# Feature tiles projected in pairs with seven half products, and their sums on VectorE

### What is the reference?

```python
h = rmsnorm(x, norm1_w) * (1.0 + scale1) + shift1        # 640 tokens x 1024
proj = h @ w_in
z, xBC, dt_raw, v = jnp.split(proj, [D_SSD, D_SSD + CONV_DIM, D_SSD + CONV_DIM + 2 * N_HEADS], axis=-1)
xBC = jax.nn.silu(centred_depthwise_conv(xBC, conv_w, conv_b))   # 12 tiles of 128 features
...
u = pool_mixer(v, pool_w, pool_scale, grid)                      # 8 tiles of 128 features
```

### What was edited?

Two feature tiles are now made together. Their weights (256 features by 1024) and the tokens (1024 by 640) are both cut into two by two blocks, and seven products of 128 features, 512 inputs and 320 tokens take the place of eight (Strassen's scheme, in Winograd's form). The four token sums are made once, by VectorE, in the space of `xs`, and are copied by a DMA into `zf` before pair 7, when `xs` is needed. For each pair VectorE makes four weight sums and adds three results out of PSUM, and ScalarE copies four. ScalarE also takes every second block of the modulation and the copies of turned tiles, which VectorE made before. The convolutions of pair p are done during pair p+1.

```diff
+def pair_orders():
+    pe, act = [], []
+    for p in range(NPAIR):
+        pe += [("P1", p)] + ([("P4", p - 1)] if p else []) + [(n, p) for n in ("P2", "P5", "P6", "P3", "P7")]
+        act += [("p1", p)] + ([("c21", p - 1)] if p else []) + [("p5", p), ("u2", p)]
+    pe, act = pe + [("P4", NPAIR - 1)], act + [("c21", NPAIR - 1)]
+    return {x: i + 1 for i, x in enumerate(pe)}, {x: i + 1 for i, x in enumerate(act)}
...
+        def operands(name, p):
+            t = turned[p >= 7]
+            return {"P1": (wblock(p, 0, 0), tokens(0, 0)), "P2": (wblock(p, 0, 1), tokens(1, 0)),
+                    "P5": (half_sums[0], t[0]), "P6": (half_sums[1], t[1]),
+                    "P3": (wblock(p, 0, 0), tokens(1, 1)), "P7": (wblock(p, 1, 0), t[2]),
+                    "P4": (wblock(p, 1, 1), t[3])}[name]
...
@@ TensorE
-                for lo, hi, o in ((0, CTX, psb[q + 1][:, 0:CTX]), (CTX, TOK, psb[q][:, :])):
-                    mm = pe.matmul(o, w[:, k, (f % 4) * P:(f % 4 + 1) * P], hT[:, k, lo:hi],
-                                   start=(k == 0), stop=(k == KT - 1))
...
+            def product(name, p, ks=range(4)):
...
+                elif name == "P5":
+                    pe.wait_ge(s_ws, weight_sums_at(p))
...
+                    if p == 7:
+                        pe.wait_ge(s_ads, 32 * AG + 16)
...
+                elif name == "P6":
+                    pe.wait_ge(s_pc, COPIED["p1", p])
...
+                elif name == "P3":
+                    pe.wait_ge(s_pc, COPIED["p5", p])
+                    pe.wait_ge(s_ws, last_sum_at(p))
+                elif name == "P7":
+                    pe.wait_ge(s_pc, COPIED["u2", p])
...
+                elif name == "P4":
+                    pe.wait_ge(s_sum, 3 * p + 3)
...
+                for k in ks:
+                    mm = pe.matmul(pair_bank(p, bank), w[:, k, :], t[:, k, :],
+                                   start=(k == 0 and name in ("P1", "P2", "P5")),
+                                   stop=(k == 3 and name in ("P4", "P2", "P3")), skip_group_check=True)
...
+            for p in range(NPAIR):
+                if p == 0:
+                    for k in range(KT):
+                        pe.wait_ge((s_hs, s_mod)[k % 2], k // 2 + 1 + k % 2)
+                        product(("P1", "P2")[k // 4], 0, [k % 4])
+                    dt_rows()
+                else:
+                    product("P1", p)
+                    product("P4", p - 1)
+                    product("P2", p)
+                product("P5", p)
+                if p == 1:
+                    cumulate()
+                if 2 * p in ADA_AT:
+                    ada_late(ADA_AT.index(2 * p))
+                product("P6", p)
+                if p == 0:
+                    dt_columns()
+                product("P3", p)
+                if 2 * p + 1 in ADA_AT:
+                    ada_late(ADA_AT.index(2 * p + 1))
+                if p == 5:
+                    turn_conv(0)
+                elif p >= 7:
+                    turn_conv(2 * p - 12)
+                product("P7", p)
+                if p == 5:
+                    turn_conv(1)
+                elif p >= 7:
+                    turn_conv(2 * p - 11)
+            product("P4", NPAIR - 1)
...
@@ ScalarE
+            for k in range(1, KT, 2):
+                for c, lo, hi in ((0, 0, CTX), (1, CTX, TOK)):
+                    i = 2 * k + c
+                    ins = act.activation(hT[:, k, lo:hi], hT[:, k, lo:hi], ACT.Identity, scale=modA[:, i:i + 1],
+                                         bias=modB[:, i:i + 1])
+                ins.then_inc(s_mod, 1)
...
+                act.dma_start(zf, xsf).then_inc(s_ads, 16)
+            def copy_pair(name, p):
...
+                act.wait_ge(s_fm, MADE[made, p])
+                if p > NVP and name in ("p1", "p5"):
+                    act.wait_ge(s_conv, 2 * (p - NVP - 1) + (1 if name == "p1" else 2))
+                for out, lo, hi in pieces(p, fh, th):
+                    ins = act.activation(out, pair_bank(p, bank)[:, lo:hi], ACT.Copy)
+                ins.then_inc(s_pc, 1)
...
@@ GpSimd
-                pool.wait_ge(s_vr, f + 1)
+                pool.wait_ge(s_sum, 3 * (f // 2) + 2 + f % 2)
+                pool.wait_ge(s_pc, COPIED["c21" if f % 2 else "u2", f // 2])
...
-            pool.wait_ge(s_adr, NQ)
+            pool.wait_ge(s_fm, MADE["P6", NPAIR - 1])
             pool.dma_start(gT_pw, w_pool.rearrange("p (g k m) -> p g k m", g=4, k=2)).then_inc(s_pw, 16)
...
@@ VectorE
+            def weight_sums(p):
...
+                    dve.wait_ge(s_fm, MADE["P6", p - 1])
+                a11, a21, a22 = wblock(p, 0, 0), wblock(p, 1, 0), wblock(p, 1, 1)
+                step(tt(half_sums[0], a21, a22, ALU.add))
+                tt(half_sums[1], half_sums[0], a11, ALU.subtract)
+                tt(a21, a11, a21, ALU.subtract).then_inc(s_ws, 1)
+            def last_weight_sum(p):
+                dve.wait_ge(s_fm, MADE["P1", p])
+                dve.wait_ge(s_ws, weight_sums_at(p))
+                tt(wblock(p, 0, 0), wblock(p, 0, 1), half_sums[1], ALU.subtract).then_inc(s_ws, 1)
+            def sum_pair(name, p):
...
+                dve.wait_ge(s_fm, MADE[made, p])
+                dve.wait_ge(s_pc, COPIED[copied, p])
+                for out, lo, hi in pieces(p, fh, th):
+                    ins = tt(out, out, pair_bank(p, bank)[:, lo:hi], ALU.add)
+                ins.then_inc(s_sum, 1)
...
+            dve.wait_ge(s_hs, KT // 2)
+            weight_sums(0)
...
+            sum_pair("C11", 0)
+            dve.wait_ge(s_dtr, 3)
...
+            weight_sums(1)
...
+            sum_pair("C12", 0)
+            dve.wait_ge(s_soft, 5)
...
+            ts(a_, a_, -1.0, None, ALU.mult).then_inc(s_a, 1)
+            sum_pair("C22", 0)
+            for p in range(1, NPAIR):
+                if p > NVP:
+                    convolve(2 * (p - NVP - 1))
+                last_weight_sum(p)
+                if p > NVP:
+                    convolve(2 * (p - NVP - 1) + 1)
+                sum_pair("C11", p)
...
+                if 2 * p in ADA_AT:
+                    ada_rows_out(ADA_AT.index(2 * p))
+                if p + 1 < NPAIR:
+                    weight_sums(p + 1)
+                sum_pair("C12", p)
...
+                if 2 * p + 1 in ADA_AT:
+                    ada_rows_out(ADA_AT.index(2 * p + 1))
+                sum_pair("C22", p)
+            convolve(CONVF - 2)
+            convolve(CONVF - 1)
```

More of the change, by code:

```diff
@@ L114, with weight_sums_at, last_sum_at @@
 INV_ALL = 4 * TOK
+NPAIR, NVP = 10, 4
+TH = TOK // 2
+def pair_orders():
[5 more added lines that the diff above has]
+    return {x: i + 1 for i, x in enumerate(pe)}, {x: i + 1 for i, x in enumerate(act)}
+MADE, COPIED = pair_orders()
+SUMMED_UP = {"T1": 2, "T2": 3, "T3": 5, "T4": 6}
+def weight_sums_at(p):
+    return 1 if p == 0 else 5 + 2 * p
+def last_sum_at(p):
+    return 4 if p == 0 else 6 + 2 * p
 class Steps:
@@ L196, in trunk_kernel @@
         dtrow = ex[:, 1300:1300 + TOK]
+        half_sums = [gT[:, :, :, :].rearrange("p j g n -> p (j g n)")[:, 256 + i * 512:768 + i * 512].rearrange(
+            "p (k c) -> p k c", k=4) for i in range(2)]
         wdt = gT[:, 0, :, :].rearrange("p a b -> p (a b)")
@@ L205, in trunk_kernel, with wblock, tokens, pair_bank @@
         btf = btok[:, :, :].rearrange("p j n -> p (j n)")
+        xsf = xs[:, :, :].rearrange("p j d -> p (j d)")
+        turned = [[t[:, i * 4 * TH:(i + 1) * 4 * TH].rearrange("p (k t) -> p k t", k=4) for i in range(4)]
+                  for t in (xsf, zf)]
+        def wblock(p, fh, kh):
+            w = ring[:, (3 + p // 2) % RING, :].rearrange("p (k c) -> p k c", k=KT)
+            c = (2 * (p % 2) + fh) * P
+            return w[:, 4 * kh:4 * kh + 4, c:c + P]
+        def tokens(kh, th):
+            return hT[:, 4 * kh:4 * kh + 4, th * TH:(th + 1) * TH]
+        def operands(name, p):
[4 more added lines that the diff above has]
+                    "P4": (wblock(p, 1, 1), t[3])}[name]
+        def pair_bank(p, i):
+            return psb[2 + 3 * (p % 2) + i][:, 0:TH]
+        def pieces(p, fh, th):
+            f = 2 * p + fh
+            if p < NVP:
+                return [(uT[:, f, th * TH:(th + 1) * TH], 0, TH)]
+            if th:
+                return [(xpad[fh][:, 132 + TH - CTX:132 + LAT], 0, TH)]
+            return [(xpad[fh][:, 1:1 + CTX], 0, CTX), (xpad[fh][:, 132:132 + TH - CTX], CTX, TH)]
         silc = btf[:, 0:KT * AR].rearrange("p (k r) -> p k r", r=AR)
@@ L289, in trunk_kernel @@
         s_dec = sem("decays_ready")
-        s_fm = sem("feature_tiles_projected")
-        s_pad = sem("conv_inputs_copied")
+        s_fm = sem("pair_products")
+        s_pc = sem("pair_products_copied")
+        s_sum = sem("pair_tiles_summed")
+        s_ws = sem("operand_sums_ready")
         s_conv = sem("conv_summed")
@@ L443, in load_ring @@
             def load_ring(m):
-                if m >= RING:
```

(233 more changed lines are left out.)

75 lines of the change are left out of this document (6 added, 69 removed).

### What does the profiler show before the change?

The page is one execution under the profiler, slowest core; times in us unless marked ns, Lnnn a source line. Parts: engine busy times, 40 slices in busy tenths (PEclk is TensorE's granted clock), DMA queues, the critical chain, the costliest instruction groups (busy, mean ns, idle before and its releaser), DMA issues.

```text
span 935.7 us, 18475 instructions
## 1 busy us (share of the span) xinstructions
PE 852.1 (91%) x7870; PEld 474.7 (51%) x7870; DVE 378.9 (40%) x769; ACT 187.3 (20%) x494; POOL 210.5 (22%) x255
## 2 busy tenths in 40 slices
PE   1899999999899999999999992899998999999945
PEld 1656655555554555554444441555555555555522
DVE  1431001644566588782313357532222222222225
ACT  4121000221232544531000022111111111111113
POOL 0169999700132433330000000000000000000022
PEclk9999999999999999999999996899999999999987
DMA  9942656781320000287000005499999999998337
GB/s 352 418 186 92 270 199 252 224 333 57 134 57 1 1 0 1 90 320 291 1 22 23 23 1 172 175 399 420 393 407 419 370 399 379 406 404 339 124 91 268
DMA packets 42520, 199.17 MB, mean 213 GB/s; under 512 B 7439, under 2 KB 16967, under 8 KB 25415
## 3 DMA queue, kind: packets, MB, share of 16 engines
q1 hardware_dynamic: 22032, 162.84, 43.8%
q0 software_dynamic: 6224, 22.55, 6.9%
q10 hardware_dynamic: 14183, 12.61, 4.2%
HBM read 175.80 MB, written 22.18 MB: 212 GB/s over the span
## 4 chain that ended last, share of the span: by engine, by line
PE 60%; DVE 6%; DMA 4%; issue 1%; ACT 1%; ACTq 0%; POOL 0%; POOLq 0%; DVEq 0%
PE bank L942 18%; PE bank L809 14%; PE bank L955 9%; PE bank L676 7%; DMA slot_out<-yT 2%; PE bank L932 2%; PE bank L774 1%; PE bank L947 1%; DVE ex L1687 1%; PE bank L714 1%; PE bank L784 1%; DMA yT<-h_dram,token_of 1%; PE bank L761 1%; PE bank L758 1%; PE bank L1060 1%
## 5 line engine op out<-in xcount | busy, mean ns | idle before, releaser
L600 PE MATMUL bank<-hT,ring 128*128 128x512 f32 (+1 forms) x640 | 178.5, 438 | 1.5 <-DVE hT L1576 1.5
L600 PEld LDWEIGHTS bank<-hT,ring 128*128 128x128 f32 x640 | 95.9, 192 | 72.1 <-issue 69.7
L1987 DVE TENSOR_TENSOR bcT<-bcT,bank 128x128 f32<-128x128 f32 x51 | 14.6, 287 | 164.1 <-ACT bcT L1303 164.1
L942 PE MATMUL bank<-ex,yT 128*32 128x256 f32 x1216 | 74.4, 387 | 1.2 <-ACT yT L1313 1.2
L942 PE MATMUL bank<-ring,yT 128*32 128x256 f32 x1248 | 75.1, 381 | 0.0
L676 PE MATMUL bank<-ring,hT 128*128 128x512 f32 x160 | 73.4, 593 | 0.1
L809 PE MATMUL bank<-ring,yT 128*128 128x512 f32 x160 | 70.9, 593 | 0.8 <-DVE yT L1748 0.8
L1502 POOL DMA_INDIRECT yT<-h_dram,token_of x16 | 15.5, 969 | 234.7 <-PE bank L932 219.0
L1494 POOL TENSOR_TENSOR ex<-ex,dts 128x512 f32<-128x512 f32 x40 | 45.2, 1131 | 83.3 <-ACT ex L1211 83.2
L1211 ACT ACTIVATE ex<-bank,dts 128x128 f32<-128x128 f32 x160 | 45.5, 370 | 49.0 <-PE bank L761 49.0
L942 PEld LDWEIGHTS bank<-ex,yT 128*32 128x32 f32 x1216 | 37.2, 111 | 27.1 <-issue 1.9
(11 more groups left out here) (317 smaller groups left out, 1192.1 us busy)
## 6 DMA issues: line engine op xcount, KB each, us to landing
ex<-w_exp SPq DMA_DIRECT2D x36, 1024.0 KB, 18.6
ring<-w_exp SPq DMA_DIRECT2D x36, 1024.0 KB, 16.2
ring<-w_ring SPq DMA_DIRECT2D x13, 2048.0 KB, 11.3
yT<-w_late SPq DMA_DIRECT2D x16, 1024.0 KB, 6.4
hT<-w_exp SPq DMA_DIRECT2D x12, 1024.0 KB, 16.1
uT<-w_exp SPq DMA_DIRECT2D x12, 1024.0 KB, 17.9
slot_out<-ex POOLq DMA_DIRECT2D x13, 512.0 KB, 17.2
ex<-x SPq DMA_DIRECT2D x5, 512.0 KB, 8.0
```

What stands on the lines that cost most here:

```text
L600: mm = pe.matmul(o, w[:, k, (f % 4) * P:(f % 4 + 1) * P], hT[:, k, lo:hi], start=(k == 0), stop=(k == KT - 1))
L942: mm = pe.matmul(psb[v % 2][g * TU:(g + 1) * TU, 0:256], xgT[b][:, k, u * TU:(u + 1) * TU], w[:, kk, g, :], start=(k == 0), stop=(k == KT ...
L1987: tt(ab[v % 2], sg[v % 2], psb[v % 2][:, P:2 * P], ALU.mult).then_inc(s_ac, 1)
```

### How long did it take before?

| what | value |
|---|---|
| time, median of 3 runs | 939.78 us |
| span of the profiled execution | 935.7 us |
| TensorE matmul busy | 852.1 us (91%) |
| VectorE / ScalarE / GpSimd busy | 378.9 / 187.3 / 210.5 us |
| passes of the feature projection (L600) | 640, first at 38.5 us, last at 243.8 us |
| ada weights, 1 MB each, issue to landing (median of 16) | 6.4 us |
| ada products (L543) between 60 and 320 us | 512 passes, 15.6 us busy |

### What did the forecast say?

The prediction took TensorE as the limit between 38 and 244 us: 22 us saved by fewer products, less 8 us given back in waits and tail, leaves 14 us. It forecast 926 us, between 917 and 938.

### Faster or slower?

New time over old: 0.9829, so faster.

The kernel after took 924.88 us (median of four runs, 920.49 to 927.45), the kernel before 939.81 us beside it. The ratio is 0.9829, with a 95% interval of 0.9807 to 0.9852: 1.7% faster, 14.9 us in the medians. The profiled execution was the one of 920.49 us, the shortest of the four; its span was 918.0 us against 935.7.

What follows compares the result with a forecast made beforehand.

Steps and rivals of the forecast that it cites:

- 22 were forecast: TensorE's feature products: Strassen's seven products for two tiles take 15.5 us instead of 17.7, saving 22 us over ten pairs.
- 0.866 ns a column: TensorE's pace in the projections, taken from twelve pairs of 512- and 128-column passes in 6.65 us.
- The softplus chain of pair 0: In pair 0 the last product waits for a sum behind this chain on VectorE, an estimated 4 us.
- Two ada products too near each other: Ada products of a pair about 4.4 us apart, weights landing 6.4 us after issue: together about 2 us lost.
- The copy of the token sums: Before pair 7, this copy perhaps gives back 1 us.
- the tail: End of the projections, with two convolutions still open: 1 us given back.
- later stages simply move forward: Stages behind the projections follow in a chain and should move forward; no separate size given.
- VectorE fits below TensorE: Per pair, VectorE's added sums (4.5 to 6 us) and convolutions (about 7) make 11 to 13 us, below 15.5.
- 546 ns for 256 columns: Price of a VectorE addition with GpSimd at work, used for sums costing 4.5 to 6 us a pair.
- strongest risk: VectorE's in-order sums, slowed by GpSimd's pooling, come late in every pair, holding TensorE 2.7 us each: 945 us.
- The convolution it priced: From pair 5 on, two convolutions on VectorE of 0.71 + 3 x 0.93 us each, about 7 us.

### Why was the prediction right, and where it was not?

**The main cause.** The time fell from 939.8 to 924.9 us because TensorE has less to do. It makes 70 products of 2.155 us where it made 20 tiles of 8.66 us, 150.9 us for 173.2, in a stretch in which it had been busy for 202.2 of 206 us. That is 22.3 us, where 22 were forecast. Put back, nine products (an eighth in nine of ten pairs) brought the time to 938.9 us, 0.9985 of the kernel before. The even split into 320 and 320 tokens is no part of it: alone it gave 940.0 us.

**The pace.** The forecast took 0.866 ns a column from the length of a group of 24 passes, which runs past the start of the next group, and applied it to both sides. From start to start it is 0.846 before and 0.842 after, so the difference of the two, 2.2 us a pair, came out right.

**What is given back was mis-sized term by term.** The softplus chain of pair 0 was forecast to hold the last product for 4 us; it held it for 1.5. Two ada products too near each other were forecast to cost 2 us in all; they cost 5.7 us of waits and 1.7 us of slow clock behind the longest. The forecast's own figures, weights that land 6.4 us after issue and products 4.4 us apart, give 2.0 us for one such pair, and three pairs waited (2.4, 1.0 and 2.3 us). The copy of the token sums (1 us) cost nothing, and the tail (1 us) became 0.5 us shorter. The sum, 8 us forecast and 8.4 measured, agrees because the errors cancel. Left out of the forecast were 4.7 us of waits and slow clock that the kernel before had itself, and that went. So the profiled stretch gave 17.8 us for the 14 forecast, and the median, 14.9 us, lies nearer the forecast by luck, since other executions took up to 7 us longer. That later stages simply move forward held in the profiled execution: behind the first pooling product it took 681.0 us, for 681.2 before.

**"VectorE fits below TensorE" held only just.** The forecast added VectorE's work to 11 to 13 us a pair and compared it with 15.5. Between 150 and 190 us VectorE was busy for 32.6 of 40 us. With the second ada product of a pair put one product later the ada waits fell to 0.3 us, and TensorE then waited 6.3 us for the convolutions of pairs 5 to 7: 921.7 us, the stretch 0.8 us shorter than in the execution of 920.5 us and 2.8 us shorter than in another of 926.3. The convolution steps took longer there, 1516 ns for 964; that the ada waits of pairs 2 to 4 had also given VectorE a head start is likely, but not shown. With GpSimd's pooling left out too, the convolution steps fell from 1516 to 890 ns and these waits vanished, 6.1 us of the stretch. So behind TensorE the next limit is VectorE slowed by GpSimd. The forecast named this as its strongest risk, at 945 us, but through the sums of every pair, where it came through the convolutions of three. One more weight sum in nine pairs brought 1.7 us of new waits at pair 7 and 929.4 us in all, part of it from products at the lower clock.

**What GpSimd slows.** The second of a pair's four weight sums, with both inputs in SBUF, took 1226 ns beside GpSimd's pooling (1063 with the ada products apart) and 692 without pooling, while sums with one input in PSUM took 483 and 489. The forecast took 546 ns for 256 columns as a price with GpSimd at work. That is a mean of six additions of 0.41 to 0.43 us and one of 1.28, and only that one ran beside a GpSimd instruction. Even so, the upper end of its range, 6 us a pair, is what the sums came to: four of 1.10 us on average and three additions of 0.48 to 0.62 us. The convolution it priced by the mean over the whole stage before (926 ns), where most convolutions ran after the pooling had ended.

The Trainium skill, "SBUF — State Buffer", section "Who interferes with whom", says that a VectorE instruction with two SBUF inputs contends with a GpSimd instruction that reads SBUF, and one with at most one SBUF input, outside certain modes, does not. These traces agree: 1226 against 692 ns for the first kind, 483 against 489 for the second. The multiplication that opens a convolution also has one SBUF input, and it was slowed all the same: 552 ns without pooling, 888 with it and 1132 with the ada products apart. Whether it runs in one of the excepted modes no run here shows.

**Not settled.** Executions of the same kernel spread over 7 us, and those of the kernel before, taken beside the experiments, as much (937.1 to 944.1). In one execution of the kernel after, of 926.3 us, 2.1 us of the excess lay in this stretch, behind longer ada waits, and about 3 us in the expert stage. There two groups of products took 2.8 us more behind nearly equal waits, one of them at a granted clock of 0.59 where the other execution had 1.00. What lets the clock fall in one execution and not in the other stays open.

### What carries over to other kernels?

Saved products counted in full here, in a stretch in which the matrix engine was busy for 98% of the time, but the next limit may lie only a few microseconds behind; take the other engines' prices from rows in which all the engines run that will run together. Work that is interleaved between the products has its transfers' lead time counted in products: shorten the stretch or move the places, and the lead has to be checked again. Removing one wait is worth only the distance to the next limit: here 5.4 us of ada waits and 1.7 us of slow products went, 6.3 us of other waits came up, and 0.8 us was left.

### What did the runs show of the hardware?

Passes of 128 and 512 columns and passes of 320 keep nearly the same pace, 0.541 us for two passes of the first kind and 0.539 for two of the second, although each pass has a weight load of about 0.19 us of its own.

A wait of TensorE may cost more than its length: behind 2.27 us without work the next product took 4.11 us for 2.42, at a granted clock of 0.59. Length alone does not decide it: behind waits of 2.47 and 2.67 us in the run with the second ada product one product later, the next product took 2.42 us. In the expert stage of the same kernel 32 passes took 1.93 us behind a wait of 2.79 us in one execution and 3.33 us behind 2.88 us in another.

A convolution step of 643 columns took 890 ns without pooling on GpSimd. Beside the same pooling work it took 964 on average in after and 1516 with the second ada product one product later, where single steps reached 2.58 us. The instructions were the same and only their moments differed; that this sets the price is likely, but was not tried by itself.
